# A chain of float32 blocks on one core: first panels in pairs, branch halves pair by pair, and three multiplies on POOL

### Which function is being tuned?

```python
for l in range(2):                              # the first block
    h = rms_norm(x, pre_norm[l]); mem_n = rms_norm(mem, mem_norm[l])
    if l == 0:
        z, gate, q_mem, g_mem = split(h @ a_w_in)
        y_br = rwkv7_time_mix(z, ...)           # 12 heads of 64, with a norm over each head
    else:
        k_sh, v_sh = split(rms_norm(x, kv_norm) @ w_kv)
        q, gate, q_mem, g_mem = split(h @ b_w_in)
        y_br = diff_attention(q, k_sh, v_sh, lam vectors ...)   # 6 heads of 128
    y_mem = memory_cross_attention(q_mem, mem_n, w_mem_kv[l])
    y = concatenate([y_br * silu(gate), y_mem * silu(g_mem)]) @ w_out[l]
    x = x + rms_norm(y, post_norm[l])
h = concatenate([meta, x])                      # 16 + 256 tokens; the second block
h = h + 0.5 * swiglu(rmsnorm(h, ffn1_norm), w_gate, w_up, w_down)
h = h + hybrid_mixer(rmsnorm(h, mix_norm), ...) # retention, top-k attention, gates, w_mix_out
h = h + 0.5 * swiglu(rmsnorm(h, ffn2_norm), w_gate, w_up, w_down)
return rmsnorm(h, final_norm)[:, 16:]
```

### What does the change do?

A group of two panels can now be computed together (`begin`, `finish`, and the step `mm_group`): each operand tile, as it comes, is multiplied with both. This is done for the first two panels of both output mixes, of layer 1's input projection, of the gate and up projections of both feed-forward blocks, of the indexer and of the mixer's output. In layer 0's output mix the group starts with the two memory tiles, ahead of the head norms, and the branch halves are split pair by pair; in layer 1 the gates and splits are issued tile by tile, the group takes the six branch tiles, then comes the last product of the memory heads, and then the two memory tiles. In `mo_add` POOL multiplies three of the four pairs by the norm. Layer 1's `lam` is computed near the start of the program.

```diff
-LAYER1_BETWEEN = [pair for h in range(1, BT) for pair in (("b_w_in", h), ("w_kv", h), ("w_kv", BT + h - 1))] \
+LAYER1_BETWEEN = [pair for h in range(1, BT) for pair in (("b_w_in", h), ("w_kv", h), ("w_kv", BT + h - 1))][1:] \
     + [("w_kv", 2 * BT - 1)] + [("b_w_in", p) for p in list(range(12, 16)) + list(range(6, 12))]
...
     order += [("w_out0", p, KT) for p in range(KT)]
-    order += [("b_w_in", 0, KT), ("w_kv", 0, KT)]
+    order += [("b_w_in", 0, KT), ("b_w_in", 1, KT), ("w_kv", 0, KT)]
     order += [(name, p, KT) for name, p in LAYER1_BETWEEN] + [("w_out1", p, KT) for p in range(KT)]
...
 STREAM = [(name, p, k0, nk) for name, p, kt in weight_order() for k0, nk in chunks_of(kt)]
+LAST_PRE1 = max(n for n, s in enumerate(STREAM) if s[0] == "b_w_in")
+LAST_H0 = STREAM.index(("a_w_in", LAYER0_LATE[-1], 0, KT))
 GROUPS = [(p, j) for p in range(2) for j in range(3)]
...
         mp1 = [sb(f"mp1{i}", [P, 2, MEM], ph) for i in range(4)]
-        mpt1 = [sb(f"mpt1{i}", [P, 2, S], ph) for i in range(2)]
+        mpt1 = [sb(f"mpt1{i}", [P, 2, S], ph) for i in range(4)]
         mst1 = [sb(f"mst1{i}", [P, 16], ph) for i in range(2)]
...
         rs_sum, rs_max, rs_ln, rs = (signal(n) for n in ("rms_sum", "rms_max", "rms_ln", "rms_done"))
+        mo_p = signal("mo_scaled_by_pool")
         sq_a, sq_v, sq_p = (signal(f"squared_by_{n}") for n in ("scalar", "vector", "pool"))
...
                 while len(ready) < min(n + depth[0] - lag, len(STREAM)):
-                    while len(n_hi) < min(len(ready) + 1 + lag, n + depth[0], len(STREAM)):
+                    while len(n_hi) < min(len(ready) + 1 + lag, n + depth[0], len(STREAM)) and split_ring.free:
                         split_hi()
+                    if len(n_hi) == len(ready):
+                        break
                     split_lo()
-                if len(n_hi) < n + depth[0]:
+                if len(n_hi) < n + depth[0] and split_ring.free:
                     split_hi()
...
+            def begin(items, part=range(KT)):
+                group, given = [], []
+                for name, panel, src, n_tok, evac in items:
+                    b, freed = bank.take()
+                    n, buf = weights(name, panel, 0)
+                    last_chunk[name, panel] = n
+                    group.append((n, buf, b, freed, src, n_tok))
+                    given.append((evac, panel, b, n))
+                do("mm_group", group, part, True, len(part) == KT)
+                return group, given, len(part) == KT, [k for k in range(KT) if k not in part]
+            def finish(begun):
+                group, given, done, rest = begun
+                if not done:
+                    do("mm_group", group, rest, False, True)
+                for n, buf, *_ in group:
+                    give_split(buf, n)
+                settle(last=False)
+                late.extend(given)
             def fill(n=1):
...
-            mem_rings = {0: (Ring(2), Ring(2), Ring(2)), 1: (Ring(4), Ring(2), Ring(2))}
+            mem_rings = {0: (Ring(2), Ring(2), Ring(2)), 1: (Ring(4), Ring(4), Ring(2))}
...
-            def mix_out(layer):
-                sbank, freed = bank.take()
+            def out_evac(layer):
                 def evac(panel, b, n):
...
                     return ((mo_y, (layer, panel)),)
-                for panel in range(KT):
-                    project(f"w_out{layer}", [panel], f"y{layer}", S, evac, keep=True)
-                    if panel > 1:
-                        do("mo_stat", layer, panel - 2, sbank, freed)
+                return evac
+            def begin_out(layer, part):
+                return begin([(f"w_out{layer}", panel, f"y{layer}", S, out_evac(layer)) for panel in range(2)], part)
+            def mix_out(layer, begun):
+                sbank, freed = bank.take()
+                finish(begun)
+                for panel in range(2, KT):
+                    project(f"w_out{layer}", [panel], f"y{layer}", S, out_evac(layer), keep=True)
+                    do("mo_stat", layer, panel - 2, sbank, freed)
                 settle()
...
             do("x_norm")
+            b, freed = bank.take()
+            do("lam", b, freed)
+            bank.give(b, (lam_e, 0))
             project("w_mem0", [3], "mem0", MEM, v_evac, keep=True)
+            do("lam_use")
             k_evac, v_evac, done1 = memory_kv(1)
...
-            def group_norm(j):
+            def norm_a(j):
                 da, f_a = bank.take()
                 do("gn_a", j, da, f_a)
-                yield
+                return da
+            def norm_b(j, da):
                 b, freed = bank.take()
...
-            skewed(group_norm(j) for j in range(3))
-            do("branch0")
-            mix_out(0)
+            do("branch0", 3)
+            da0 = norm_a(0)
+            begun = begin_out(0, (6, 7))
+            norm_b(0, da0)
+            da1 = norm_a(1)
+            norm_b(1, da1)
+            da2 = norm_a(2)
+            do("branch0", 0)
+            norm_b(2, da2)
+            do("branch0", 1)
+            do("branch0", 2)
+            mix_out(0, begun)
             do("phase", 0)
...
                     "w_kv": lambda p_: ("kvn", S, k_evac if p_ < 6 else v_evac)}
-            project("b_w_in", [0], "pre1", S, q_evac, hook=lambda: stat("pre1"), keep=True)
+            finish(begin([("b_w_in", p, "pre1", S, q_evac) for p in range(2)]))
+            stat("pre1")
             do("kv_split")
             project("w_kv", [0], "kvn", S, k_evac)
-            b, freed = bank.take()
-            do("lam", b, freed)
-            bank.give(b, (lam_e, 0))
             between.extend(LAYER1_BETWEEN)
...
+            memory_ends = []
             def memory_stream(j):
...
                             tmp.give(t, (sil1, (which, i)))
+                memory_ends.append(g)
+            skewed([diff_head(h) for h in range(BT)] + [memory_stream(j) for j in range(MT)])
+            for i in range(BT):
+                do("branch", i)
+            begun = begin_out(1, range(BT))
+            for g in memory_ends:
                 for _ in g:
                     pass
-            skewed([diff_head(h) for h in range(BT)] + [memory_stream(j) for j in range(MT)])
-            do("branch")
-            mix_out(1)
+            do("branch", BT)
+            do("branch", BT + 1)
+            mix_out(1, begun)
             do("phase", 1)
...
-                for panel in range(FT):
-                    project(f"ffn{n}_gate", [panel], f"ffn{n}", FFN_TOK[n], gate_evac,
-                            hook=None if panel else (lambda: stat(f"ffn{n}")), keep=True)
+                finish(begin([(f"ffn{n}_gate", 0, f"ffn{n}", FFN_TOK[n], gate_evac),
+                              (f"ffn{n}_up", 0, f"ffn{n}", FFN_TOK[n], up_evac)]))
+                stat(f"ffn{n}")
+                for panel in range(1, FT):
+                    project(f"ffn{n}_gate", [panel], f"ffn{n}", FFN_TOK[n], gate_evac, keep=True)
                     project(f"ffn{n}_up", [panel], f"ffn{n}", FFN_TOK[n], up_evac, keep=True)
...
-            project("idx", [5], "mixq", S, idx_evac, hook=mix_stat, keep=True)
-            project("idx", [4], "mix", T, idx_evac, keep=True)
+            finish(begin([("idx", 5, "mixq", S, idx_evac), ("idx", 4, "mix", T, idx_evac)]))
+            mix_stat()
             project("idx", [0, 1], "mixq", S, idx_evac, keep=True)
...
-            project("mix_out", list(range(KT)), "mg", S, mix_evac)
+            finish(begin([("mix_out", p, "mg", S, mix_evac) for p in range(2)]))
+            project("mix_out", list(range(2, KT)), "mg", S, mix_evac)
             do("phase", "mix", last_chunk["mix_out", KT - 1])
...
                         g.tensor_tensor(sq_x[:, k, :], x1(k), rstd[:, 0:S], ALU.mult).then_inc(*xr.up(k))
+                elif kind == "mo_rs":
+                    layer = a[0]
+                    on.wait_ge(*rs.past(f"mo{layer}"))
+                    for k in range(2, KT, 2):
+                        on.wait_ge(*mo_y.past((layer, k + 1)))
+                        y2 = MO[layer][0][:, k:k + 2, :]
+                        g.tensor_tensor(y2, y2, rstd[:, 0:S].unsqueeze(1).broadcast_to([P, 2, S]), ALU.mult).then_inc(
+                            *mo_p.up((layer, k)))
                 elif kind == "zero":
...
                 elif kind == "branch0":
-                    for j in range(3):
-                        on.wait_ge(*gn.past(j))
-                        s.activation(xh[:, 2 * j:2 * j + 2, 0:S], pair(ysb, j), ACT.Copy, scale=1.0).then_inc(
-                            *in_hi.up(("y0", j)))
-                    on.wait_ge(*ym.past((0, MT - 1)))
-                    s.activation(xh[:, BT:KT, 0:S], qm0[:, :, :], ACT.Copy, scale=1.0).then_inc(*in_hi.up(("y0", 3)))
+                    j, = a
+                    on.wait_ge(*used.past(LAST_H0))
+                    on.wait_ge(*(gn.past(j) if j < 3 else ym.past((0, MT - 1))))
```

(68 more changed lines are left out.)

### Where does the old version spend its time?

How to read it: one execution, slowest core, us unless ns; L and a number is a source line. 1 busy time by engine, 2 the same in 40 slices (tenths; PEclk the granted TensorE clock), 3 DMA queues, 4 the chain that set the end, 5 groups by cost and what they waited for, 6 DMA issues and landing times.

```text
span 1341.1 us, 23841 instructions
## 1 busy us (share of the span) xinstructions
PE 1237.2 (92%) x9682; PEld 1186.1 (88%) x9682; DVE 849.3 (63%) x1482; ACT 625.5 (47%) x1078; POOL 169.2 (13%) x166
## 2 busy tenths in 40 slices
PE   6977878886998889999999999989999999999997
PEld 6977878686897879999999998888999999999997
DVE  5666944556666576665468764758656667776642
ACT  5765333344455464444344344543345444655431
POOL 2125310200000002120002100005100000112200
PEclk9998889987999889999999999999999999999999
DMA  6433310131343355555434543235554445655560
GB/s 247 158 110 103 100 35 1 33 126 47 130 152 112 111 202 188 179 172 164 143 125 157 174 157 96 94 110 173 170 168 163 136 137 186 221 187 181 162 196 32
DMA packets 53597, 185.78 MB, mean 139 GB/s; under 512 B 6768, under 2 KB 8944, under 8 KB 53232
## 3 DMA queue, kind: packets, MB, share of 16 engines
q1 hardware_dynamic: 53056, 181.23, 41.9%
q10 hardware_dynamic: 432, 3.03, 0.6%
HBM read 183.19 MB, written 1.05 MB: 137 GB/s over the span
## 4 chain that ended last, share of the span: by engine, by line
PE 72%; DVE 15%; ACT 8%; issue 3%; DMA 1%; POOL 1%; ACTq 0%; DVEq 0%; POOLq 0%
PE bank L2372 20%; PE bank L2375 20%; PE bank L2373 20%; DVE wl L1825 3%; ACT wh L1472 2%; PE bank L2384 2%; PE bank L2447 1%; PE bank L2434 1%; DVE zl L1917 1%; DVE sqr L1921 1%; PE bank L2393 1%; PE bank L2482 1%; ACT scb L1705 1%; PE bank L2357 1%; ACT L1449 1%
## 5 line engine op out<-in xcount | busy, mean ns | idle before, releaser
L2372 PE MATMUL bank<-xh,wh 128*128 128x256 f32 (+1 forms) x2008 | 588.1, 293 | 20.8 <-DVE xl L2071 10.6
L2375 PE MATMUL bank<-xh,wl 128*128 128x256 f32 (+1 forms) x2008 | 576.0, 287 | 6.1 <-DVE wl L1825 6.1
L2373 PE MATMUL bank<-xl,wh 128*128 128x256 f32 (+1 forms) x2008 | 576.5, 287 | 0.0
L1825 DVE TENSOR_TENSOR wl<-raw,wh 128x1024 fp32r<-128x1024 f32 (+1 forms) x343 | 421.5, 1234 | 239.4 <-ACT wh L1472 237.9
L1472 ACT ACTIVATE wh<-raw 128x1024 fp32r<-128x1024 f32 (+1 forms) x343 | 356.1, 1044 | 317.0 <-PE bank L2375 304.6
L2372 PEld LDWEIGHTS bank<-xh,wh 128*128 128x128 f32 x2008 | 384.8, 192 | 31.0 <-issue 22.2
L2375 PEld LDWEIGHTS bank<-xh,wl 128*128 128x128 f32 x2008 | 386.3, 192 | 7.5 <-DVE wl L1825 7.5
L2373 PEld LDWEIGHTS bank<-xl,wh 128*128 128x128 f32 x2008 | 385.8, 192 | 0.8
L1423 POOL TENSOR_TENSOR hl<-tmp,hh 128x272 fp32r<-128x272 f32 (+1 forms) x44 | 53.4, 1214 | 442.2 <-ACT hh L1738 442.2
L2372 PE MATMUL bank<-hh,wh 128*128 128x272 f32 (+1 forms) x352 | 100.3, 285 | 0.0
L2373 PE MATMUL bank<-hl,wh 128*128 128x272 f32 (+1 forms) x352 | 100.2, 285 | 0.0
(11 more groups left out here) (350 smaller groups left out, 1536.9 us busy)
## 6 DMA issues: line engine op xcount, KB each, us to landing
raw<-w_ffn_gate SPq DMA_DIRECT2D x44, 512.0 KB, 3.6
raw<-w_ffn_up SPq DMA_DIRECT2D x44, 512.0 KB, 3.6
raw<-w_a_w_in SPq DMA_DIRECT2D x29, 512.0 KB, 3.5
raw<-w_ffn_down SPq DMA_DIRECT2D x32, 448.0 KB, 3.4
raw<-w_w_out SPq DMA_DIRECT2D x16, 512.0 KB, 3.5
raw<-w_b_w_in SPq DMA_DIRECT2D x16, 512.0 KB, 4.2
raw<-w_ffn_down SPq DMA_DIRECT2D x16, 512.0 KB, 3.5
raw<-w_ret SPq DMA_DIRECT2D x16, 512.0 KB, 3.6
```

What stands on the lines that cost most here:

```text
L1825: v.tensor_tensor(lo[:, c], raws[n % N_RAW][:, c], hi[:, c].bitcast(F32), ALU.subtract).then_inc(*w_lo.up(n))
L2372: pe.matmul(ps, hi[:, c], x_hi(k), start=(k == 0), stop=False)
L2373: pe.matmul(ps, hi[:, c], x_lo(k), start=False, stop=False)
L2375: last = pe.matmul(ps, lo[:, c], x_hi(k), start=False, stop=(k == kt - 1))
```

### What were the times without the change?

| what | value |
|---|---|
| median of 3 runs | 1342.36 us (1341.41 to 1342.43) |
| time of the profiled execution | 1342.88 us |
| its span | 1341.1 us |
| TensorE busy | 1237.2 us, 92% |
| VectorE busy | 849.3 us, 63% |
| ScalarE busy | 625.5 us, 47% |
| POOL busy | 169.2 us, 13% |
| chain that ended last, by engine | TensorE 72%, VectorE 15%, ScalarE 8%, issue 3% |
| mean granted TensorE clock | 0.969 |

### Faster or slower?

Change in run time: -0.25%.

| | before | after |
|---|---|---|
| median, 11 runs each | 1342.43 us (1341.40 to 1344.48) | 1339.20 us (1337.10 to 1342.01) |
| ratio, 95% interval | | 0.9975 (0.9967 to 0.9984) |
| profiled execution: time, span | 1342.88, 1341.1 us | 1338.11, 1336.3 us |
| mean granted clock | 0.969 | 0.976 |

The change gives 3.2 us, a quarter of a per cent, where 11.4 us were forecast. The profiled execution after lies 1.1 us under the median of its kernel, so by the two spans the lead is 4.8 us.

A forecast was written before the change was run, and what follows sets the result against it. TensorE, 92% busy, was the bound: gains only where it waits or runs at the lower clock. Terms 6.6 + 1.0 + 3.3 + 2.0 + 1.0 + 0.5 - 2.9 = 11.5 us off 1342.4; predicted 1331.0 us, range 1325.0 to 1337.0.

The forecast's parts named there:

- POOL's multiplies take 0.61 us each from VectorE's chain and give 0.5 us a layer: After both output mixes: three multiplies leave VectorE's chain, but TensorE with two panels is near the pace; 1.0 us gained.
- the way in which the time could end slower: POOL's multiplies slow VectorE on every pair, freed buffers starve third panels, the heads' gaps open fully: 1345.5 us; slower 0.03.
- The second panel fits nearly whole into the paced stretch: 3.3 us each: Inputs of layer 1 and the first feed-forward block: a second panel's 24 matmuls fit while TensorE is paced; 6.6 us gained.
- Layer 0's branch: Layer 0's output mix: memory pair and first pair of both panels, 24 matmuls, run ahead of the former start; 3.3 us.
- Layer 1's output mix, 2.0 us: Layer 1's branch: 36 matmuls run early, but the last memory product then stands behind them; 2.0 us gained.
- 2.9 us lost in the heads and to the weight buffers: Two of three weight buffers come free together, and layer 1's heads lose one gap-filling panel; minus 2.9 us.
- 0.5 us for lambda: Layer 1's lambda, moved early, removes a short wait; 0.5 us gained.
- The later hand-overs: Mixer, its output and the second feed-forward block: these wait little, so 1.0 us gained.

### Why was the prediction wrong?

It forecast 1331 us, within 1325 to 1337; measured were 1339.2 us. The change did make the kernel faster, but by 3.2 us (0.25%, ratio 0.9975), not by 11.4.

**Main cause.** Three parts of the change cost most of what its pairs of panels bring. With all multiplies of the residual put back on VectorE, the last memory product put back ahead of the pair in layer 1, and the first two indexer panels one after the other again, the kernel took 1329.1 us, ratio 0.9898 to the kernel before. The largest of the three is POOL: with the multiplies alone put back the kernel took 1335.2 us.

Where the lead came from and went, by the shift of the same instructions in the two profiles (one panel of 24 matmuls counted as 2.9 us where it has moved across a mark):

| stretch | forecast, us | by the traces | what decided |
|---|---|---|---|
| layer 0, to the norm of its output mix | 3.3 | 3.4 | two memory tiles and the first pair taken early |
| inputs of layer 1 and of the first feed-forward block, with POOL's multiplies | 7.6 | 2.2 | VectorE held up by POOL |
| layer 1's heads, with lambda | 0.5 - 2.9 | -1.5 | one panel less to fill their gaps (not tested by itself) |
| layer 1's output mix | 2.0 | 0.6 | memory product behind the pair |
| indexer | within the 1.0 below | -1.9 | norm behind two panels |
| mixer output and second feed-forward block | 1.0 | 2.0 | the pair |
| sum | 11.5 | 4.8 | |

1. *The step that failed most: POOL's multiplies take 0.61 us each from VectorE's chain and give 0.5 us a layer.* They left VectorE, but while POOL worked VectorE's own instructions stretched: two residual adds of 0.69 us took 1.63 and 1.75 us and the first split 1.48 instead of 0.48 us, so the first operand tile reached TensorE 5.6 us after VectorE's first multiply instead of 3.3 us. POOL itself took 1.71 us for each multiply. With the multiplies on VectorE these durations went back to 0.69 and 0.48 us, and from the norms of the two output mixes to those of the next inputs the kernel took 36.8 instead of 39.8 us, and 4.0 us less as a whole. The Trainium skill, on the page "SBUF — State Buffer", section "Who interferes with whom", states: "A DVE instruction with two SBUF inputs contends with a GpSimd instruction that reads SBUF", and under "Summary: rules for kernel authors" that the second one to issue is blocked until the first has finished. The trace agrees: the add and the split have two inputs in SBUF, the first add ended 0.55 us after POOL's first multiply (299.98 after 299.44), and the first split 0.28 us after POOL's third (303.07 after 302.78). The forecast had named this only as the way in which the time could end slower, without reading that both engines would work on SBUF operands at the same moment. The trace of the kernel before had already shown the price: of its sixteen splits of the memory input, which also read two operands from SBUF, the four beside POOL's work took 0.83 us and the others 0.47 to 0.48 us (ns: shortest, median, longest):

```profile
L1840 DVE SCALAR_TENSOR_TENSOR ml<-work,cols,mh x16: 471/480/831, 10.7 to 27.5; 128x256 fp32r<-128x256 f32 x16
```

2. *"The second panel fits nearly whole into the paced stretch: 3.3 us each."* The pair does run at a higher granted clock, 0.81 and 0.85 in these stretches instead of 0.68 and 0.74. But it starts later, and 48 matmuls behind a late start end late: up to the end of the first feed-forward block 2.2 us were gained at both inputs together, POOL included. In two other kernels with POOL's multiplies, one with layer 1's memory product moved and one with the indexer's panels one after the other, it was 0.7 and 0.9 us; with all multiplies on VectorE it was 6.0 us, of the 6.6 that were forecast for the two pairs. So the pairs were sized nearly right, and it was POOL that took their gain. In the kernel before, the same move of the multiplies to POOL made no difference that can be told (1341.4 us, ratio 0.9994, 0.9984 to 1.0005), although the first tile was just as late: behind it stood a single panel, which then ran without waits, in the first of the two stretches at a clock of 0.77 instead of 0.68. The medians are 1342.4 and 1341.4 us with one panel, without and with POOL, and 1335.2 and 1339.2 us with two: it is the pair that makes the first tile's time count. I had expected 0.3 to 0.9 us a layer of loss there, and it did not show.

3. *Layer 0's branch, 3.3 us.* By the traces the stretch up to the norm of layer 0's output mix gained 3.4 us, in the way that was forecast: 24 matmuls, twelve from 260.17 us and twelve from 269.95 us on, ran ahead of the former start of the first panel at 271.72 us. The twelve matmuls of the memory tiles pushed the head norms back by 1.4 us (their last matmuls went from 266.29 to 267.65 us), and the pair more than returned it.

4. *Layer 1's output mix, 2.0 us, and 2.9 us lost in the heads and to the weight buffers.* With 0.5 us for lambda, the factor of layer 1's attention that is now computed near the start, the forecast comes to -0.4 us and the traces to -1.0 us, near each other by luck, as two misses of opposite sign cancel. Behind the heads, at the last gates that VectorE writes, the changed kernel was 3.1 us ahead, which is 1.5 us less than at the norm of the layer's input and not 2.4 us less (before, after):

```profile
424.51 0.75 DVE L2084 SCALAR_TENSOR_TENSOR gate<-bank,rstd 128x256 f32<-128x256 f32 x2
...
421.45 0.75 DVE L2149 SCALAR_TENSOR_TENSOR gate<-bank,rstd 128x256 f32<-128x256 f32 x2
```

   From there to the norm of the output mix it gained 0.6 us and not 2.0 us. TensorE waited 5.6 us ahead of the pair, did the memory products (1.95 us) behind its six branch tiles, at 442.21 us, and waited 0.9 us again for the tiles made from them. With the products ahead of the pair they filled that wait, and from the norm of the layer's input to the norm of its output mix the kernel took 150.1 instead of 153.5 us; the output mix alone then gained 3.7 us instead of 0.6 us. The whole time fell by 1.0 us only, with overlapping intervals (0.9965, 0.9951 to 0.9978, against 0.9967 to 0.9984), so this part rests on the trace.

5. *The later hand-overs, 1.0 us together.* At the indexer what ends last is the norm: rope, its tables and the scores hang on it. The pair set the norm's matmuls behind one more panel to save a wait of 0.8 us, and VectorE then waited 5.4 instead of 3.7 us for the norm. From the last residual tile to the scores it took 27.5 us, and 25.7 us with the two panels one after the other, as before the change. That kernel took 1336.1 us, 3.1 us less; the trace gives this step 1.8 us of it. At the mixer's output and the second feed-forward block, where what follows is paced by TensorE, the lead grew by 2.0 us.

What stays open: the three parts undone together gave 10.1 us against 8.1 us for the sum of each alone and 8.3 us for the sum of the stretches that they touch, and the spans of the two profiles differ by 8.7 us; the five or more executions behind each figure differ by 2 to 5 us among themselves, and nothing here tells whether the rest is more than that. How much of the loss in layer 1's heads goes to the missing panel and how much the early lambda gave back was not measured apart either.

### What carries over to other kernels?

Before a multiply leaves VectorE for POOL, see what VectorE does meanwhile: where its instructions read two operands from SBUF, as here, they can stretch; look at the durations of VectorE's instructions under POOL's span, not at the instructions that have gone. Take two panels together where the next stage is paced by TensorE, and keep one panel where a reduction behind the first panel releases everything else. When work is set ahead of other work in TensorE's queue, put into the wait that opens there what is already free to run, and weigh such moves by the stretch in the trace, since a whole time that scatters by 2 to 5 us hides them.

### What did the runs show of the hardware?

While POOL multiplied two SBUF operands of 128x512 float32 (1.71 us each, back to back), VectorE's adds of the same size took 1.63 to 1.75 us and a 128x256 split 1.48 us, against 0.69 and 0.48 us alone, and the profile books this as busy time, not as a wait: in the kernel before, with nothing but these multiplies moved to POOL, VectorE's busy time rose from 849.3 to 851.4 us although six multiplies of 0.69 us had left it. POOL pays too: its gate multiplies of 128x256 took 0.72 us each in the kernel before, with VectorE idle, and up to 0.91 us in the changed kernel beside VectorE's. In layer 1's branch, while POOL multiplied the gates, VectorE's first multiplies of 128x256 took up to 0.95 instead of 0.41 us in the same way (VectorE, changed kernel):

```profile
435.81 0.95 DVE L2108 TENSOR_TENSOR rh<-rh,gate 128x256 f32<-128x256 f32 x1
...
437.02 0.41 DVE L2108 TENSOR_TENSOR rh<-rh,gate 128x256 f32<-128x256 f32 x1
```

An instruction of VectorE that reads one of its two operands from PSUM did not stretch. The multiplies of a PSUM bank in the changed kernel's mixer took 0.41 to 0.44 us all of them, several of which ran beside POOL's additions (one at 700.77 us, for example, within POOL's 1.77 us from 699.59 us on):

```profile
L2248 DVE TENSOR_TENSOR tmp<-bank,tb x21: 414/421/441, 692.9 to 949.0; 128x256 f32<-128x256 f32 x12, 128x272 f32<-128x272 f32 x9
```

A late start of TensorE need not cost anything in its own stretch: in the kernel before with the multiplies on POOL the panel of layer 1's input started later but without gaps, the granted clock over the stretch was 0.77 instead of 0.68, and the stretch took 14.70 instead of 15.86 us. That is one execution of each, and by the next norm the difference was gone.

The granted clock differs between executions where the code does not. Behind a wait of 2.9 us eight matmuls took 3.42 us at a clock of 0.57 in one profile and 1.97 us at 1.00 in another, and with POOL's multiplies the stretch from the norm of layer 0's output mix to that of the next input took 17.55, 18.45 and 18.52 us in three kernels that are the same up to there. A single stretch of one profile is not to be read finer than this.
